# Weight loads of seven slots from the start, and two small inputs moved from SyncE's queue to ScalarE's

## What was changed

The first 21 slots were six loads of 3 and 4 slots; they become three loads of 7, as in the rest of the stream. In `before` the sizes of the first loads are 3, 4, 3, 4, 3, 4, 7, 7, ... slots, in `after` 7, 7, 7, 7, ... SyncE's first issue is now the first load of weights. The loads of `p_raw` (64 KB) and `con` (256 KB) are issued by ScalarE, ahead of `gain`, `xt`, the cache and the history.

```diff
-SMALL_FIRST = 21
+SMALL_FIRST = 0
@@ SyncE
-            nc.sync.dma_start(p_raw[:, :], p_in).then_inc(p_loaded, 16)
-            nc.sync.dma_start(con[:, :], consts).then_inc(con_in, 16)
             for n in range(len(LOADS)):
                 load(n)
@@ ScalarE
+            nc.scalar.dma_start(p_raw[:, :], p_in).then_inc(p_loaded, 16)
+            nc.scalar.dma_start(con[:, :], consts).then_inc(con_in, 16)
             nc.scalar.dma_start(gain[:, :], gains_in).then_inc(gain_in, 16)
```

## The computation

```python
n  = rmsnorm(h, g_mix);  z = n @ w_in            # -> q | k | v | u | g_a | g_b
A  = window_attention(q, k, v, ...)              # ALiBi, learned sinks
B  = pool_mix(u, ...) per group @ pool_group_w * pool_scale
h += (sigmoid(g_a) * (A @ w_branch_a) + sigmoid(g_b) * (B @ w_branch_b)) @ w_out
h += square(relu(rmsnorm(h, g_mlp) @ w_up)) @ w_down
e  = rmsnorm(p @ w_ple_proj, g_ple_post)         # p: the projection's input
h += sigmoid(rmsnorm(h, g_ple) @ w_ple_gate) * e
y  = rmsnorm(h, g_final)
```

## Baseline

| | before |
|---|---|
| median time (lowest to highest of 3) | 729.94 us (729.76 to 733.68) |
| the profiled execution's own time | 731.27 us |
| its span, slowest core (all cores 724.6 to 729.5) | 729.5 us |
| PE busy | 583.1 us (80%) |
| queue q1 (SyncE's) | 12848 packets, 243.41 MB, 96.9% of 16 engines |
| chain that ended last | DMA 76%, PE 21% |
| GB/s, 40 slices: the first | 271 |
| the second to the 39th | 335 to 354, mostly 340 to 349 |

### One profiled run, no edit

How to read it: one execution, slowest core, us unless ns; L and a number is a source line. 1 busy time by engine, 2 the same in 40 slices (tenths; PEclk the granted TensorE clock), 3 DMA queues, 4 the chain that set the end, 5 groups by cost and what they waited for, 6 DMA issues and landing times.

```text
span 729.5 us, 5749 instructions; the slowest of 8 cores (724.6 to 729.5 us)
## 1 busy us (share of the span) xinstructions
PE 583.1 (80%) x2561; PEld 228.0 (31%) x2561; DVE 64.6 (9%) x154; ACT 68.1 (9%) x136; POOL 9.4 (1%) x14
## 2 busy tenths in 40 slices
PE   1889989888789877787887778796677768888886
PEld 0434434323233322222222222232122222222555
DVE  1602100000001101100000000000000000000124
ACT  0302300001000001100100001000000000000102
POOL 0100000000000000000000000000000000000001
PEclk9999999979899998799988989887898896777687
DMA  8999999999999999999999999999999999999992
GB/s 271 338 354 340 338 349 343 342 344 344 347 342 336 348 345 341 341 340 353 349 346 340 349 342 344 341 349 347 336 341 344 346 341 341 339 348 346 348 335 107
DMA packets 13417, 245.07 MB, mean 336 GB/s; under 512 B 1648, under 2 KB 2032, under 8 KB 3536
## 3 DMA queue, kind: packets, MB, share of 16 engines
q1 hardware_dynamic: 12848, 243.41, 96.9%
q10 hardware_dynamic: 544, 1.30, 0.7%
HBM read 243.85 MB, written 0.85 MB: 335 GB/s over the span
## 4 chain that ended last, share of the span: by engine, by line
DMA 76%; PE 21%; SPq 1%; DVE 1%; issue 0%; ACT 0%; DVEq 0%
DMA raw<-in_weights 76%; PE acc L422 16%; PE acc L402 2%; PE side L503 1%; SPq L319 1%; PE acc L407 1%; PE side L472 1%; PE acc L423 0%; ACT att L589 0%; PE side L499 0%; DVE att L668 0%; DVE mx L674 0%; DVE sig L775 0%; PE side L414 0%; PE side L453 0%
## 5 line engine op out<-in xcount | busy, mean ns | idle before, releaser
L422 PE MATMUL acc<-raw,hid 128*64 128x512 f32 x256 | 143.0, 718 | 41.5 <-DMA raw<-in_weights 41.5
L422 PE MATMUL acc<-raw,st_a 128*64 128x512 f32 x256 | 138.0, 689 | 39.6 <-DMA raw<-in_weights 39.5
L423 PE MATMUL acc<-raw,hid 128*64 128x512 f32 x256 | 143.0, 718 | 0.0
L423 PE MATMUL acc<-raw,st_a 128*64 128x512 f32 x256 | 138.1, 689 | 0.0
L422 PEld LDWEIGHTS acc<-raw,hid 128*64 128x64 f32 x256 | 39.4, 162 | 140.1 <-issue 80.7
L422 PE MATMUL acc<-raw,x_st 128*64 128x512 f32 x128 | 66.4, 662 | 11.9 <-DMA raw<-in_weights 11.8
L422 PEld LDWEIGHTS acc<-raw,st_a 128*64 128x64 f32 x256 | 37.1, 156 | 123.9 <-issue 83.3
L423 PE MATMUL acc<-raw,x_st 128*64 128x512 f32 x128 | 66.5, 662 | 0.0
L503 PEld LDWEIGHTS side<-pair,z 128*128 128x128 f32 x324 | 44.3, 211 | 35.5 <-issue 35.5
L503 PE MATMUL side<-pair,z 128*128 128x64 f32 x324 | 49.5, 301 | 0.4
L422 PE MATMUL acc<-raw,st_b 128*64 128x512 f32 (+1 forms) x94 | 38.8, 563 | 10.1 <-DMA raw<-in_weights 10.1
(11 more groups left out here) (116 smaller groups left out, 310.6 us busy)
## 6 DMA issues: line engine op xcount, KB each, us to landing
raw<-in_weights SPq DMA_DIRECT2D x55, 3584.0 KB, 34.7
raw<-in_weights SPq DMA_DIRECT2D x9, 2048.0 KB, 33.7
raw<-in_weights SPq DMA_DIRECT2D x10, 1536.0 KB, 32.0
raw<-in_weights SPq DMA_DIRECT2D x3, 1024.0 KB, 39.6
raw<-in_weights SPq DMA_DIRECT2D x4, 512.0 KB, 35.1
xt<-in_x ACTq DMA_DIRECT2D x2, 512.0 KB, 12.0
out_y<-sig SPq DMA_DIRECT2D x2, 256.0 KB, 2.2
con<-in_consts SPq DMA_DIRECT2D x1, 256.0 KB, 8.6
```

The costliest lines, as they stand in the source:

```text
L422: nc.tensor.matmul(acc[n % ACCS][0:T, col:col + cols], stationary(stage, j, k), w, start=first, stop=last)
L423: mm = nc.tensor.matmul(acc[n % ACCS][T:P, col:col + cols], stationary(stage, j, k + 1), w2, start=first, stop=last)
```

## Measured

Run time went up by 2.1%.

| | before | after |
|---|---|---|
| median time | 729.94 us | 747.59 us |
| fast runs, after over before | | 1.0211 (95% interval 1.0191 to 1.0230) |
| predicted | | 735.5 us (731.5 to 740.0) |
| span of core 4 | 727.1 us | 742.6 us |
| queue q10 (ScalarE's) | 544 packets, 1.30 MB | 832 packets, 1.63 MB |

The kernel is 2.1% slower by the fast runs, some 15.4 us. The slowing was forecast, at 5.6 us; the time is outside the range.

The account below looks back on a forecast made before the run. The weight stream was taken as the bound: by 60 us 16.2 + 1.2 = 17.4 MB moved instead of 19.42, 2.0 MB less, costing 5.8 us and never regained, giving 735.5 us, range 731.5 to 740.0.

Parts of the forecast that it names:

- The weight stream bounds the kernel, and what is lost early is not given back: Whole kernel: DMA engines nine tenths busy or more after the first slice, some 344 GB/s; 5.8 us lost early stays lost.
- The two queues share the engines one packet against one, a packet being a row: Early loads: packets, each one partition's row, alternate one against one; after the change weight packets are 28 KB.
- The inputs up to x and the ring's four loads pass at 344 GB/s, so that x is there at 47 and 49 us: Start: 15.5 MB pass from about 2 to 47 us with x's first half; its second half lands at about 49.
- The earlier start: First 10 us: included in the sum; what they lack now was put at about 3 us.
- From x to the issue of the fifth load: 1.9 us for ScalarE's square, 3.5 for two evacuations, their turning and slots 4 to 6: After x's second half lands at about 49 us: square 1.9 us, then P2's and P3's evacuations, turning and slots some 3.5.
- The second term: After the square: P2's and P3's evacuations, their turning and slots 4 to 6 take some 3.5 us.
- the 56.4 forecast: Weight stream: flows again at 56.4 us, with 2 us taken from the fifth load's issue to its bytes.
- From then on the stream is full: After the weights flow again at 56.4 us: the stream is full to the end, so nothing gives the loss back.

## Afterwards

### Why the slowing was foreseen and its size was not

The main cause is shown: the second half of x landed at 55.5 us instead of 16 to 17, because its short rows had to take turns, one for one, with weight rows of 28 KB, behind three other inputs. TensorE could not go past slot 3, the last that needs no x; the ring that holds the loaded weights, 28 slots of 0.52 MB, filled; the weight stream, whose queue had taken 96.9% of the 16 engines' time before, moved next to nothing from about 56 to 66 us (0 GB/s to 64 us, then 14) and 331 GB/s instead of 344 from 70 to 120. It takes both parts of the change: with the two inputs back on SyncE's queue the kernel took 731.76 us, with the small first loads back 732.47 us, beside 730.39 us for the kernel before in the same session (the changed kernel had taken 747.59 beside 729.94). With the changed kernel's four first loads cut into rows of 4 KB it took 732.71 us.

The forecast had the direction and this cause, and it was short by some 10 of the 15.4 us. Three steps failed: the rate at which x and the weights share the engines, the time TensorE takes after x, and a stream that is full again at once.

**The weight stream bounds the kernel, and what is lost early is not given back.** Right. On one core 5.2 MB fewer had moved by 120 us, 15.1 us at 344 GB/s, and the span grew by 15.5 us; from 120 us on the rates are equal (343 and 343).

**The two queues share the engines one packet against one, a packet being a row.** Right: 548 packets of one queue against 539 of the other between 2 and 50 us, with 14.34 MB and 0.82 MB. The four loads of 128 rows each are 576 packets of the weights' queue, 144 a load, so each has 16 packets beside its rows. From 3.5 to 5 us it was 15 of the one and 15 of the other, after the 16 engines had taken up one row of weights each, so a turn was one row.

**The inputs up to x and the ring's four loads pass at 344 GB/s, so that x is there at 47 and 49 us.** This step failed, and it is the largest part of the miss. While the two queues shared the engines they moved 316 GB/s (2 to 50 us), and the end was thinner (246 GB/s from 50 to 54 us); x was there at 54.5 and 55.5. That is 6.5 of the missing microseconds. The earlier start gave what the prediction put at about 3 us: 1.04 MB more in the first 10 us, 3.0 us.

**From x to the issue of the fifth load: 1.9 us for ScalarE's square, 3.5 for two evacuations, their turning and slots 4 to 6.** The second term was too small. The square took 1.9 us, the rest 6.2, from 57.6 us to the issue at 63.8. Slot 4 took 1.98 us, where it had taken 1.08 us in the kernel before, and three slots at 1.08 already make 3.2 of the 3.5 us. TensorE had stood idle for 24 us. The stretches of core 7 of the changed kernel, which took up work again at 56.8 us and whose slot 4 also took 1.98 us (stretch, length, busy time of PE, PEld, DVE, ACT, POOL, granted clock, DMA share, GB/s), show a granted clock of 0.50 in the idle time and until 60 us:

```profile
42.00:48.00 6.00, 0.00 (x0) 0.00 (x0) 0.00 (x0) 0.00 (x0) 0.00 (x0) 0.50 1.02 317
56.00:58.00 2.00, 1.19 (x6) 0.68 (x8) 1.76 (x1) 1.69 (x6) 0.00 (x0) 0.50 0.00 0
58.00:60.00 2.00, 2.00 (x12) 0.72 (x8) 2.00 (x3) 0.00 (x0) 0.00 (x0) 0.50 0.00 0
60.00:62.00 2.00, 2.00 (x19) 1.36 (x20) 2.00 (x4) 1.81 (x3) 0.00 (x0) 0.95 0.00 0
```

From 62 to 64 us it was 1.00 on this core. What set the granted clock was not tested by a run. With 6.5 us for x and 2.7 us here, the weights flowed again at 66 us instead of the 56.4 forecast.

**From then on the stream is full.** This step failed in kind. TensorE, now 34 us later than before at slot 12, is busy for 48.5 of the 50 us from 70 to 120 (47.3 before, but then with loaded slots ahead of it), and the loads go out as it frees slots: they land 15 to 20 us after their issue, where they took 30 to 38 us before. Keys and values, slots 12 to 19, take it 14.2 us, 1.8 us a slot, against 1.5 us a slot that the stream needs (3.67 MB at 344 GB/s for seven). From 70 to 120 us 0.65 MB fewer moved than before, 1.9 us. What this step weighs shows where the first wait was shortened: with ScalarE's square of x moved behind the two evacuations, the fifth load went out 2.6 us earlier in the mean of the cores but the sixth no earlier (73.4 us beside 73.0), the time stayed (751.16 us beside 750.25 us for the changed kernel on the same chip), and on one core no byte moved from 71 to 74 us while TensorE worked without a pause. So the gap and the pace after it were not independent costs here, to be added up.

Why TensorE got no further with the square moved is read from the traces and was not tested by a run: after slot 9 it needs the sums that VectorE makes of x and of the projection (job NE), 9 us of work that begins when x has been squared, and on each of the eight cores it stood idle 1.4 to 1.9 us for them. It came to slot 12 at 69.5 us in the mean, and at 69.2 with the square where it was.

How much lateness the ring takes is seen from the landing of x's second half: at 36.4 us the kernel took 732.5 us, at 42.5 us 736.3 us, at 55.5 us 747.6 us.

### What to carry to other kernels

When a small input shares the DMA engines with a stream on another queue, count its rows and those of the inputs ahead of it on its queue, and set as many of the stream's rows beside them: here 40 rows an engine stood beside 32 rows of 28 KB, the whole ring, and the second half of x landed at 55.5 us. The length of the stream's rows counts: with rows of 4 KB in those loads x was used at 21.8 us. So does the queue an input stands on: with `p_raw` and `con` back on SyncE's queue, and the rows still of 28 KB, it was used at 21.5 us. After a late start, work out the pace of the consumer as well as the gap: here a fifth load issued 2.6 us earlier left the sixth at 73.4 us, beside 73.0.

### What the runs showed of the hardware that was not expected

What the DMA engines moved differed from stretch to stretch (all on core 4). In the changed kernel, from 2 to 50 us, weight rows of 28 KB passed beside input rows of 0.4 to 4 KB, and 316 GB/s moved. In the run with rows of 4 KB, from 7 to 18 us, it was 266 GB/s. In the kernel before, from 70 to 120 us, with all inputs landed, it was 344 GB/s. But from 7 to 18 us of the kernel before, weight rows of 12 and 16 KB passed beside the inputs, with the last rows of `con` among them at first, and 342 GB/s moved (242 from 7 to 10 us, 379 from 10 to 18):

```profile
DMA packets 513, 3.76 MB, mean 342 GB/s; under 512 B 55, under 2 KB 55, under 8 KB 305
...
q1 hardware_dynamic: 245, 2.91, 75.8%
q10 hardware_dynamic: 268, 0.84, 25.4%
```

So inputs on a second queue do not by themselves account for the 316 and 266 GB/s. No run tested what sets the rate. The busy share did not tell it: it was 0.99 at 320 GB/s (changed kernel, 10 to 50 us), and 1.00 at 344 GB/s (kernel before, 70 to 120 us).

Core 4 of the changed kernel, in its first profile, shows a granted clock of 1.00 while its slot 4 took 1.98 us, nearly twice the 1.08 us of the kernel before; core 7 shows 0.50 from 56 to 60 us, where its slot 4 took 1.98 us. The trace of core 4 has its first clock record at 62.3 us, and ahead of it the view shows 1.00. Here the length of the matmuls is the safer sign.
